# Pooling layer: the sums of squares of strips 0 to 3 for norm 3 taken earlier in TensorE's order

**Profile.** One profiled execution on the slowest core, in us unless ns is written; L12 is line 12 of the kernel. 1 busy time (PEld: TensorE's weight loads), 2 busy tenths in 40 slices (PEclk: granted clock), 3 DMA queues, 4 the chain that ended last, 5 costly groups with the idle time before them and its releaser, 6 DMA issues.

```text
span 3353.4 us, 54607 instructions
## 1 busy us (share of the span) xinstructions
PE 3272.4 (98%) x23699; PEld 3071.9 (92%) x23699; DVE 1716.3 (51%) x2660; ACT 1070.3 (32%) x1270; POOL 125.7 (4%) x168
## 2 busy tenths in 40 slices
PE   7999999999999989999999999998899999999999
PEld 4788898988899878999999999998899999999999
DVE  4336464555746675444444444446645555555555
ACT  2232322322233333223333222324333333333334
POOL 0000000000000020000000000002000000000001
PEclk8999999999999999999999999998899999999999
DMA  9886867768656567876777777773244444444443
GB/s 332 274 288 193 273 207 266 233 216 284 206 188 214 174 224 270 282 239 238 243 254 245 239 244 239 251 245 102 89 149 151 151 150 148 150 151 151 151 148 110
DMA packets 505009, 701.16 MB, mean 209 GB/s; under 512 B 21149, under 2 KB 427102, under 8 KB 504441
## 3 DMA queue, kind: packets, MB, share of 16 engines
q1 hardware_dynamic: 483136, 619.26, 55.7%
q0 software_dynamic: 20544, 75.02, 7.0%
q10 hardware_dynamic: 1090, 3.39, 0.3%
HBM read 656.11 MB, written 41.48 MB: 208 GB/s over the span
## 4 chain that ended last, share of the span: by engine, by line
PE 92%; DVE 4%; DMA 2%; ACT 1%; issue 0%; POOL 0%; ACTq 0%; SPq 0%; DVEq 0%; POOLq 0%
PE pair L1479 80%; PE adab L1492 4%; PE m L1458 1%; DMA sb_raw<-in_ada_w 1%; PE m L1745 1%; PE m L1709 1%; DVE sb_w_lo L936 1%; DMA sb_o_s<-in_ada_w 1%; DVE sb_big L1278 1%; PE pair L1458 0%; DVE sb_h_lo L1029 0%; PE adab L1597 0%; DVE sb_big L1013 0%; DVE sb_X L1050 0%; PE m L1597 0%
## 5 line engine op out<-in xcount | busy, mean ns | idle before, releaser
L936 DVE TENSOR_TENSOR sb_w_lo<-sb_raw,sb_w_hi 128x1024 fp32r<-128x1024 f32 x792 | 966.6, 1223 | 1172.5 <-ACT sb_w_hi L616 1166.2
L616 ACT ACTIVATE sb_w_hi<-sb_raw 128x1024 fp32r<-128x1024 f32 x792 | 838.3, 1060 | 1886.5 <-PE pair L1479 1598.5
L1479 PE MATMUL pair<-sb_h_hi,sb_w_hi 128*128 128x320 f32 x4480 | 1042.5, 314 | 18.5 <-DVE sb_h_lo L1031 7.4
L1479 PE MATMUL pair<-sb_h_lo,sb_w_hi 128*128 128x320 f32 x4480 | 1026.1, 311 | 0.0
L1479 PE MATMUL pair<-sb_h_hi,sb_w_lo 128*128 128x320 f32 x4480 | 1025.7, 311 | 0.0
L1479 PEld LDWEIGHTS pair<-sb_h_hi,sb_w_hi 128*128 128x128 f32 x4480 | 751.6, 189 | 50.3 <-issue 41.4
L1479 PEld LDWEIGHTS pair<-sb_h_lo,sb_w_hi 128*128 128x128 f32 x4480 | 754.6, 189 | 0.0
L1479 PEld LDWEIGHTS pair<-sb_h_hi,sb_w_lo 128*128 128x128 f32 x4480 | 753.7, 189 | 0.0
L1479 PE MATMUL pair<-sb_y_hi,sb_w_hi 128*128 128x320 f32 x1840 | 424.8, 312 | 2.9 <-DVE sb_y_lo L1266 2.9
L1479 PE MATMUL pair<-sb_y_lo,sb_w_hi 128*128 128x320 f32 x1840 | 419.4, 309 | 0.0
L1479 PE MATMUL pair<-sb_y_hi,sb_w_lo 128*128 128x320 f32 x1840 | 419.3, 309 | 0.0
(11 more groups left out here) (269 smaller groups left out, 1507.9 us busy)
## 6 DMA issues: line engine op xcount, KB each, us to landing
sb_raw<-in_ffn_w_in SPq DMA_DIRECT2D x352, 512.0 KB, 3.6
sb_big<-in_ada_w SPq DMA_DIRECT2D x194, 512.0 KB, 5.1
sb_raw<-in_ret_w_in SPq DMA_DIRECT2D x192, 512.0 KB, 5.8
sb_raw<-in_ffn_w_out SPq DMA_DIRECT2D x176, 512.0 KB, 3.5
sb_raw<-in_ada_w SPq DMA_DIRECT2D x96, 512.0 KB, 5.2
sb_big<-in_state_ret POOLq DMA_DIRECT2D x32, 1024.0 KB, 8.1
sb_raw<-in_ret_w_out SPq DMA_DIRECT2D x64, 512.0 KB, 3.6
out_state_ret_sample<-sb_big POOLq DMA_DIRECT2D x32, 1024.0 KB, 5.8
```

Source lines behind the costliest of these rows:

```text
L616: A(w_hi[s][:, :, :], raw[slot][:, :, :], ACT.Copy).then_inc(hi_done, 1)
L936: V.tensor_tensor(w_lo[s][:, :, :], raw[slot][:, :, :], w_hi[s][:, :, :].bitcast(F32), ALU.subtract)\
L1479: ins = MM(to[m], w[s][:, k, P * m:P * m + P], x[:, c, :], start=first and k == 0 and n == 0, stop=last and k == BK - 1 and n == 2)
```

**Timings so far.**

| what | value |
|---|---|
| median of 3 runs | 3359.46 us (3356.28 to 3361.04) |
| the profiled execution | 3355.24 us, its span 3353.4 us |
| mean granted TensorE clock | 0.984 |
| PE busy | 3272.4 us (98%) |
| DVE busy | 1716.3 us (51%) |
| ACT busy | 1070.3 us (32%) |

**Task.**

```python
def rmsnorm(x, g):
    xf = x.astype(jnp.float32)
    xf = xf * lax.rsqrt(jnp.mean(xf * xf, axis=-1, keepdims=True) + EPS)
    return (xf * g.astype(jnp.float32)).astype(x.dtype)
...
def pool_mixer(u, hist, hist_len, w, scale):
...
    for gi, win in enumerate(POOL_WINDOWS):          # (2, 4, 8, 16)
...
        s = cs[:, P + 1:P + 1 + T, sl] - cs[:, P + 1 - win:P + 1 - win + T, sl]
...
    m = jnp.concatenate(means, axis=-1) - full[:, P:]
    y = jnp.einsum('btgc,gce->btge', m.reshape(B, T, POOL_GROUPS, POOL_GC), w).reshape(B, T, D) * scale
...
        x = x + g1[:, None] * out
        h = rmsnorm(x, norm_ffn_g[i]) * (1.0 + sc2[:, None]) + sh2[:, None]
        x = x + g2[:, None] * swiglu(h, ffn_w_in[i], ffn_w_out[i])
```

**Change tried.** On TensorE the sums of strips 0 and 1 move from behind strip 4 and the last product of the samples' history to in front of strip 4, with the wait on the staged history ahead of them. The sum of strip 2 moves from behind strip 5 to in front of it. The sum of strip 3 moves from between the halves of strips 6 and 7 to in front of both halves. The sums of strips 4 to 7 stay. ScalarE, VectorE and GpSimd keep their programs.

```diff
--- before.py
+++ after.py
@@ -1919,7 +1919,7 @@
                         if half:
                             ins.then_inc(gemm_done, 1)
                     if not half:
-                        sum_strip(3), sum_strip(4)
+                        sum_strip(4)
                 C.n["gemm"] += 2
                 C.n["strip"] += 2
 
@@ -1943,12 +1943,13 @@
             turn_new_history(3)
             pool_samples(2)
             pool_gemm(3)
+            pe_.wait_ge(u_staged, 4)
+            sum_strip(0), sum_strip(1)
             pool_gemm(4)
             pool_samples(3)
-            pe_.wait_ge(u_staged, 4)
-            sum_strip(0), sum_strip(1)
+            sum_strip(2)
             pool_gemm(5)
-            sum_strip(2)
+            sum_strip(3)
             pool_halves()
             sum_strip(5), sum_strip(6), sum_strip(7)
```

**Forecast.** Around the change ScalarE's and VectorE's waits, not TensorE, were taken to hold the stage, with TensorE getting close to critical. The terms 6.7 - 2.8 + 1.7 = 5.6 us gave 3353.9 us, range 3350.5 to 3358.0.

**After the run.** Run time stayed within half a per cent, down by 0.22%.

The changed kernel took 3350.97 us (median of 8 runs, 3345.99 to 3354.83) against 3357.07 us for the kernel before (8 runs): a ratio of 0.9978, 95% interval 0.9968 to 0.9989. By this ratio it is faster by 0.22%, about 7.4 us, with an interval of 3.7 to 10.7 us (0.11 to 0.32%). The two medians differ by 6.1 us, 0.18%. The profiled executions span 3347.1 us and 3353.4 us.

The account below looks back on a forecast made before the run.

Parts of the forecast that it names:

- The release itself: Pooling stage: sum of strip 0 moves earlier, bringing ScalarE's square, both splits and VectorE's chain to the fifth residual 5.3 us forward.
- One sum fewer between the halves: Between the halves of strips 6 and 7: strip 3's sum goes where TensorE waits, gaining 1.4 us.
- The second half keeps its clock: Second half of strips 6 and 7: behind only one sum it should keep its clock, giving 1.7 us back.
- The low clock makes TensorE critical: Fifth and sixth strips: work moved ahead slows each by 1.7 us, costing 2.8 us beyond VectorE's slack.
- The gain reaches the end: Behind the pooling stage: all 5.6 us pass on to the end, since the feed-forward is bound by TensorE.
- The slower case: Clock low for both strips and both halves: 6.8 us plus 1 us lost against 6.7 gained, about 3361 us; slower 0.03.

Follow-up runs that it names:

- sums 3 and 4 apart: Kernel before with the sum of strip 4 moved between the second half's two products, sum 3 left behind the first half; stage 42.01 us against 40.01, one run.

**Why the gain was larger than forecast: the release was right, the clock's toll on one strip was not.**

The measure here is the stage: from the start of strip 3 of the pooling layer to VectorE's variance operation of norm 3. It took 40.01 us before and 32.71 us after, 7.30 us less. TensorE makes strips 6 and 7 together in two halves; "the halves" are these.

**The main cause of the measured gain: ScalarE's square of strip 2 no longer waits behind a strip and a history product (the small product for the samples' window means) on TensorE.** Its buffer came free only with the sum of strip 0. The move shortened that wait from 9.03 to 3.72 us and VectorE's idle time behind it from 6.90 to 1.59 us. The residual of strip 5, for which TensorE's last product of the first half waited before, ended 5.3 us earlier. The first half was done 4.28 us earlier, which is the larger part of the 7.30 us; the other 3.02 us lie behind it, in one sum fewer between the halves and in the clock. Removing the wait by a third buffer, with TensorE's old order, finished the first half 4.38 us earlier; the stage was then 3.34 us shorter and the time 0.9986 of the kernel before. Holding the square back until strip 4 was done, with everything else of the change kept, took the gain away: 0.9997, where the change has 0.9978. That run overstates the effect, since the square came 1.45 us later than in the kernel before and one product lost another 1.45 us to the lower clock.

The Trainium skill, "Perfetto Trace Analysis", section "Optimization Strategy", says to find the gaps on the engine that one wants to speed up, then what they wait for, and to make that start sooner. The trace agrees: VectorE's gap of 6.90 us fell to 1.59 us when the sum of strip 0 started sooner. The engine to look at was VectorE, although TensorE is busy for 98% of the span; TensorE idled for 2.62 us in this stage.

**The release itself (forecast: the square, the splits and VectorE's chain up to the residual of strip 5 come 5.3 us earlier).** Right: 5.3 us at that residual, both in the changed kernel and with only sums 0 and 1 moved.

**One sum fewer between the halves (forecast 1.4 us).** Right in the changed kernel: 1.29 us in place of 2.77 us, 1.48 us. It is no independent term, though. With sum 3 moved alone the ratio was 0.9996, because the lower clock moved into the pieces around it.

**The second half keeps its clock (forecast 1.7 us).** Its size was nearly right, 3.72 us in place of 5.26 us. Its reason, one sum in front instead of two, was wrong: with only sums 0 and 1 moved, the second half took 3.71 us behind two sums, in both of two traces, and behind one sum it took 5.03 us where sum 3 alone was moved. That the term came out is luck.

**The low clock makes TensorE critical (forecast a loss of 2.8 us): the step that failed.** It supposed that strips 4 and 5 would each be slowed by 1.7 us. Strip 4 was (5.26 us against 3.60 us for strip 3). Strip 5 was not: it took 3.71 us at a granted clock of 1.00, where it had taken 5.66 us at 0.62 before. So TensorE fell behind VectorE, whose residual of strip 5 came 5.32 us earlier, by only 5.32 - 4.28 = 1.04 us. Even this loss comes from a moved sum: with only sums 0 and 1 moved, strip 4 was as slow and the first half was done 22.38 us behind the start of strip 3, against 23.42 us in the changed kernel, which has the 1.29 us of sum 3 in front of the halves. Moving sum 3 thus gained 1.48 us and cost 1.04 us. The whole is 4.28 us up to the first half, 1.48 us for the sum and 1.54 us for the second half: 7.30 us, the difference of the stages. The forecast of 5.6 us lacked the 1.8 us by which the loss was too large, and so put the likeliest outcome within 0.2%. Measured were 0.22% with an interval of 0.11 to 0.32%, so that on which side of 0.2% the gain lies stays open.

The median of 3350.97 us lies just inside the stated range of 3350.5 to 3358.0 us, and not by the gain alone: the forecast started from 3359.46 us, the median of three runs, and eight runs of the kernel before have 3357.07 us.

**The gain reaches the end.** Right: 959.2 and 959.1 us from norm 3 to the end.

**The slower case** (a low clock in strips 4 and 5 and in both halves, about 3361 us) did not come. The granted clock of the stage rose from 0.83 to 0.95.

**What stays open is why the clock of one stretch falls in one order and not in another.** The orders with sums 0 and 1 in front of strip 4 and ScalarE released had 0.95 in three traces; the four that left sums 0 and 1 behind the history product had 0.82 or 0.83. In those, the history product and two sums follow each other without a strip between, and the second of these sums and strip 5 behind it are slow (with the third buffer the two sums took 3.88 us and strip 5 5.62 us). That stood before the fall in all four, but no run tested it by itself. TensorE's idle time does not explain every fall: with the third buffer it idled for 0.03 us in the stage and still had 0.82. But it goes with some. Where TensorE stood idle for 2.87 to 3.19 us right in front of the last product of the first half (sum 3 alone moved, sums 3 and 4 apart, square 2 held back), that product took 2.54 to 3.45 us; behind 0.20 to 1.72 us of idle time it took 1.99 or 2.00 us. No run tested this either. So the losses to the clock in those three kernels may come from the wait ahead of the product and not from the place of the sums.

The Trainium skill, "TensorE: Matmul & The Clock Gate", Part 1, says that the number of matmuls that one kernel runs at the lower clock at its start varies from run to run. The one order traced twice came out the same in this stage both times. But strip 0, with the same work ahead of it in all kernels, took 5.3 us in three traces and 6.1 to 6.3 us in the five others; TensorE had idled for 2.32 us in front of it in the three and for 2.61 to 3.05 us in the five. The place of the change does vary there, and a single trace of a short stretch carries about 1 us of it.

**What to carry to other kernels.**

When an engine waits for a buffer whose reader sits in another engine's queue, look at what stands in front of the reader there: moving 2.8 us of short work, the sums of strips 0 and 1, ahead of a strip removed 5.3 us of wait on two engines. Moving just those two sums was enough: it gave 0.9971 of the time before, all moves together 0.9978, and the intervals overlap. Count the wait that a move takes away and the time that it puts in front of other work; here they were 5.3 us and 1.04 us. Don't book a clock gain of 1 to 2 us for one stretch from a rule of thumb: the sum of strip 3 moved alone was to save 1.4 us by itself and 1.5 us by the clock, and saved nothing.

**What the runs showed of the hardware.**

- Twenty-four matmuls of 320 columns took 3.56 to 3.72 us where the granted clock was 1.00, and 5.0 to 6.3 us where it was 0.50 (the lower level, 1.2 GHz) for part of them. In the stage that is up to 2.1 us for one strip (5.66 us for strip 5 in the kernel before).
- The sums of one column are slowed as well: the 24 of two sums took 2.77 us at the full clock, and 3.88 us (third buffer) and 4.03 us (sum 3 alone moved) where it fell among them.
- Keeping TensorE busy did not keep its clock: with 0.03 us of idle time in 36.67 us the granted clock was 0.82, and with 0.04 us in 32.71 us it was 0.95. The first is the old order with a third buffer, the second the changed kernel; they differ in the order of the work and in that buffer.
